# Two more picks ahead of the feed-forward norm, and four other weight halves kept in SBUF

## The edit

The kept halves are other ones. In layer 0 they were the four halves of `W_OUT0` and `W_OUT1` and are now one half each of `GB1`, `W_ATTN`, `W_OUT1` and the third query chunk; in layer 1 they were the four halves of `GB0` and `GB1` and are now one half each of `ZV`, `GB0`, `W_OUT0` and the third query chunk. All of them have 1 MB. The halves that are no longer kept go through `w_ring`. In steps 1 to 3, VectorE takes three more picks before it adds the output projection, ScalarE three more gelus before the root of the norm, and TensorE two more picks before it transposes the normed block; what follows is moved by two picks.

```diff
-KEPT = [[(c, j) for c, j in [(W_OUT0, 0), (W_OUT0, 1), (W_OUT1, 0), (W_OUT1, 1)]],
-        [(c, j) for c, j in [(GB0, 0), (GB0, 1), (GB1, 0), (GB1, 1)]]]
+KEPT = [[(GB1, 0), (W_ATTN, 1), (W_OUT1, 0), (W_QRY0 + 2, 0)],
+        [(ZV, 0), (GB0, 0), (W_OUT0, 0), (W_QRY0 + 2, 0)]]
...
                 project_out(d, 1)
-                v_picks(e, 77, 82)
+                v_picks(e, 77, 84)
                 xf_transposes(d)
-                v_picks(e, 82, 84)
+                v_picks(e, 84, 86)
                 query(d, 0)
-                v_picks(e, 84, 88)
+                v_picks(e, 86, 90)
                 sides(d, 0)
...
-                gelus(e, 64, 70)
+                gelus(e, 64, 69)
                 take_mergedT(d)
-                gelus(e, 70, 76)
+                gelus(e, 69, 79)
                 root()
-                gelus(e, 76, 80)
+                gelus(e, 79, 82)
                 take_xfT(d)
-                gelus(e, 80, 84)
+                gelus(e, 82, 86)
                 take_query(d, 0)
...
                 merge(d)
-                picks(e, 67, 76)
+                picks(e, 67, 79)
                 add_mixer(d)
-                picks(e, 76, 78)
+                picks(e, 79, 81)
                 ffn_norm_end(d)
-                picks(e, 78, 86)
-                route_among(d, 0, e, 86, 2)
-                route_among(d, 1, e, 104, 2)
-                picks(e, 122, ACC_AT)
+                picks(e, 81, 88)
+                route_among(d, 0, e, 88, 2)
+                route_among(d, 1, e, 106, 2)
+                picks(e, 124, ACC_AT)
                 take_acc(e)
```

More of the change, by code:

```diff
@@ L740, in _ @@
                 project_out(d, 1)
-                v_picks(e, 77, 82)
+                v_picks(e, 77, 84)
                 xf_transposes(d)
-                v_picks(e, 82, 84)
+                v_picks(e, 84, 86)
                 query(d, 0)
-                v_picks(e, 84, 88)
+                v_picks(e, 86, 90)
                 sides(d, 0)
-                v_picks(e, 88, 89)
+                v_picks(e, 90, 91)
                 query(d, 1)
-                v_picks(e, 89, 93)
+                v_picks(e, 91, 95)
                 sides(d, 1)
                 query(d, 2)
-                v_picks(e, 93, 98)
+                v_picks(e, 95, 100)
                 query(d, 3)
-                v_picks(e, 98, 102)
+                v_picks(e, 100, 104)
                 sides(d, 2)
                 sides(d, 3)
-                v_picks(e, 102, 106)
+                v_picks(e, 104, 108)
                 if e == 0:
@@ L760, in _ @@
                     spread_gains(LAYER_ROWS, 2)
-                    v_picks(e, 106, 110)
+                    v_picks(e, 108, 112)
                     spread_gains(LAYER_ROWS + 2 * VEC_ROWS, 4)
-                    v_picks(e, 110, PICKS)
+                    v_picks(e, 112, PICKS)
                 elif e == 2:
@@ L766, in _ @@
                     spread_gains(DEPTH * LAYER_ROWS, 2)
-                    v_picks(e, 106, PICKS)
+                    v_picks(e, 108, PICKS)
                 else:
@@ L1022, in _ @@
                 take_attnT(d)
-                gelus(e, 64, 70)
+                gelus(e, 64, 69)
                 take_mergedT(d)
-                gelus(e, 70, 76)
+                gelus(e, 69, 79)
                 root()
-                gelus(e, 76, 80)
+                gelus(e, 79, 82)
                 take_xfT(d)
-                gelus(e, 80, 84)
+                gelus(e, 82, 86)
                 take_query(d, 0)
-                gelus(e, 84, 86)
+                gelus(e, 86, 88)
                 take_sides(d, 0)
-                gelus(e, 86, 88)
+                gelus(e, 88, 90)
                 take_query(d, 1)
-                gelus(e, 88, 92)
+                gelus(e, 90, 94)
                 take_sides(d, 1)
                 take_query(d, 2)
-                gelus(e, 92, 98)
+                gelus(e, 94, 100)
                 take_query(d, 3)
                 gate_exps(d, 0)
-                gelus(e, 98, 102)
+                gelus(e, 100, 104)
                 take_sides(d, 2)
                 take_sides(d, 3)
[L1044 to L1052, removed]
+                gelus(e, 104, 118)
                 gate_exps(d, 1)
@@ L1055, in _ @@
                     take_ln(4, 4)
-                gelus(e, 116, PICKS)
+                gelus(e, 118, PICKS)
             e = STEPS - 1
```

## The computation

```python
def reference(x, ...):
    h = x
    for l in range(DEPTH):                                  # 2 layers
        xn = rms_norm(h, norm_mix_g[l])
        z = xn @ w_in[l]                                    # 1024 -> 3840
        q, k, v, z_gmlp, g_a, g_b = jnp.split(z, SPLIT_POINTS, axis=-1)
        ...
        merged = (jax.nn.sigmoid(g_a) * (attn @ w_attn_branch[l])
                  + jax.nn.sigmoid(g_b) * (spat @ w_gmlp_branch[l]))
        h = h + merged @ w_out[l]
        h = h + peer(rms_norm(h, norm_ffn_g[l]), peer_w_query[l], peer_sub_keys[l], peer_u[l], peer_v[l])
    return rms_norm(h, final_norm_g)

def peer(xn, w_query, sub_keys, u_tab, v_tab):
    ...                                                     # top 16 of 128 x 128 keys, for each of 8 heads
    u = jnp.take(u_tab, et, axis=0)
    h = jax.nn.gelu(jnp.einsum('td,tkd->tk', xt, u), approximate=False)
    v = jnp.take(v_tab, et, axis=0)
    return jnp.einsum('tk,tkd->td', gt * h, v)
```

## Where the time went without the edit

| what | value |
|---|---|
| median of 3 runs | 1651.34 us |
| the profiled execution: its time / its span | 1648.19 us / 1646.4 us |
| mean granted TensorE clock | 0.918 |
| moved by DMA | 665.06 MB, mean 404 GB/s |
| DMA queue of the gathered picks | 536.90 MB in 73,728 packets |
| DMA queue of the weights | 127.29 MB in 20,752 packets |
| busy share: PE / DVE / ACT / POOL | 78% / 70% / 36% / 37% |
| largest part of the chain that ended last | DMA, 42% of the span |

### Its profile

The page is one execution under the profiler, slowest core; times in us unless marked ns, Lnnn a source line. Parts: engine busy times, 40 slices in busy tenths (PEclk is TensorE's granted clock), DMA queues, the critical chain, the costliest instruction groups (busy, mean ns, idle before and its releaser), DMA issues.

```text
span 1646.4 us, 13402 instructions
## 1 busy us (share of the span) xinstructions
PE 1291.0 (78%) x3892; PEld 634.1 (39%) x3892; DVE 1149.8 (70%) x2442; ACT 591.4 (36%) x1701; POOL 611.4 (37%) x523
## 2 busy tenths in 40 slices
PE   8999986888974978789795588888897467576664
PEld 4455633444731433334562243344473122222221
DVE  2228789755788756865579866885569888866566
ACT  2314353523333324633233324552324334333332
POOL 0003323533345322343234532353234544555541
PEclk9999988999988989999799799989999888988997
DMA  9958999999999999999999999999999999999996
GB/s 370 409 222 329 421 421 410 410 422 355 411 422 421 422 422 421 417 421 422 413 421 421 422 421 421 406 370 421 422 421 421 421 422 421 422 421 423 420 423 259
DMA packets 94594, 665.06 MB, mean 404 GB/s; under 512 B 12318, under 2 KB 12346, under 8 KB 14394
## 3 DMA queue, kind: packets, MB, share of 16 engines
q0 software_dynamic: 73728, 536.90, 78.8%
q1 hardware_dynamic: 20752, 127.29, 19.0%
q10 hardware_dynamic: 42, 0.03, 0.0%
HBM read 663.14 MB, written 1.05 MB: 403 GB/s over the span
## 4 chain that ended last, share of the span: by engine, by line
DMA 42%; PE 29%; DVE 17%; ACT 6%; issue 5%; POOL 2%; DVEq 0%; POOLq 0%; ACTq 0%
DMA uv_ring<-in_peer_uv,ids 40%; PE ps L637 11%; PE ps L457 8%; DVE uv_ring L1331 6%; PE ps L593 5%; DVE h L1343 4%; PE ps L552 2%; POOL uv_ring L429 2%; DMA w_ring<-in_w_halves 1%; ACT L909 1%; ACT coef L913 1%; ACT diag L923 1%; ACT turned L841 1%; PE ps L606 1%; ACT L899 1%
## 5 line engine op out<-in xcount | busy, mean ns | idle before, releaser
L637 PE MATMUL ps<-uv_ring,diag 128*128 128x512 f32 x1488 | 773.6, 663 | 279.9 <-ACT diag L923 269.3
L429 POOL DMA_INDIRECT uv_ring<-in_peer_uv,ids x512 | 610.0, 1191 | 1005.2 <-PE ps L637 682.0
L1331 DVE SCALAR_TENSOR_TENSOR uv_ring<-xf,uv_ring 128x1024 f32<-128x1024 f32 x512 | 618.8, 1224 | 309.1 <-DMA uv_ring<-in_peer_uv,ids 302.5
L637 PEld LDWEIGHTS ps<-uv_ring,diag 128*128 128x128 f32 x1488 | 292.0, 208 | 713.4 <-ACT diag L923 375.8
L909 ACT ACTIVATE acts<-dots 128x1 f32<-128x1 f32 x512 | 103.4, 202 | 826.5 <-DVE uv_ring L1331 826.0
L1343 DVE SCALAR_TENSOR_TENSOR h<-uv_ring,coef,h 128x1024 f32<-128x1024 f32 x140 | 179.5, 1282 | 42.3 <-ACT coef L913 42.1
L457 PE MATMUL ps<-w_ring,xT_both 128*128 128x512 f32 (+1 forms) x464 | 197.5, 580 | 10.2 <-ACT xT_both L866 5.6
L913 ACT ACTIVATE coef<-acts,gates 128x1 f32<-128x1 f32 x512 | 150.9, 295 | 16.6
L923 ACT ACTIVATE diag<-ident,coef 128x128 f32<-128x128 f32 x372 | 149.4, 402 | 14.5 <-PE ps L637 2.6
L457 PEld LDWEIGHTS ps<-w_ring,xT_both 128*128 128x128 f32 x464 | 89.7, 196 | 112.4 <-issue 101.0
L593 PEld LDWEIGHTS ps<-xT_both,w_ring 128*128 128x128 f32 x1024 | 116.6, 192 | 6.6 <-issue 5.3
(11 more groups left out here) (142 smaller groups left out, 732.0 us busy)
## 6 DMA issues: line engine op xcount, KB each, us to landing
w_ring<-in_w_halves SPq DMA_DIRECT2D x98, 1024.0 KB, 10.5
w_kept<-in_w_halves SPq DMA_DIRECT2D x8, 1024.0 KB, 15.0
uv_ring<-in_peer_uv,ids POOLq DMA_INDIRECT x512, 17.1
uv_ring<-in_w_halves SPq DMA_DIRECT2D x6, 1024.0 KB, 11.8
w_ring<-in_w_halves SPq DMA_DIRECT2D x8, 512.0 KB, 10.2
keysT<-in_keys_t SPq DMA_DIRECT2D x2, 1024.0 KB, 11.1
h<-in_x SPq DMA_DIRECT2D x2, 512.0 KB, 6.5
out_trunk<-xf SPq DMA_DIRECT2D x2, 512.0 KB, 5.2
```

The source lines that it names most:

```text
L429: pool.indirect_dma_start(out=uv_ring[:, n % RING, :, :].rearrange("p t d -> p (t d)"), out_offset=None, in_=peer_uv, in_offset=bass.Indir ...
L637: mm = pe.matmul(acc[:, j * BANK:(j + 1) * BANK], diag[:, i % DIAGS, :], uv_ring[:, n % RING, 1, j * BANK:(j + 1) * BANK], start=(c == 1), ...
L1331: vec.scalar_tensor_tensor(out=row, in0=xf[n // PICKS % BLOCKS][:, :], scalar=1.0, in1=row, op0=ALU.mult, op1=ALU.mult, accum_out=dots[:, ...
```

## Forecast, written ahead of the run

DMA was taken to bound the kernel from about 130 us. Counting 9 of 12.2 us from the two holes and 1.5 us at the start gave 10.5 us, hence 1641 us, range 1634 to 1649 us.

## Measured

About level: a run takes 0.46% less time than it did.

After the change the kernel takes 1643.97 us (median of 6 runs, 1641.49 to 1645.45), before it 1651.23 us (6 runs, 1649.09 to 1653.05): a ratio of 0.9954 with a 95% interval of 0.9943 to 0.9964, or 7.3 us less. The profiled execution after took 1644.36 us over a span of 1642.6 us. That of before took 1648.19 us, quicker than each of the six, so the two traces differ by 3.8 us only.

The account below looks back on a forecast made before the run.

Parts of the forecast that it names:

- Bound by DMA: From about 130 us until the last slice, nearly every slice moves 421 or 422 GB/s; only idle DMA can be won.
- The hole of step 1: Output projection, 380 to 410 us: 6.3 us lost; extra picks and output halves in the weight ring fill it.
- The hole at the scores of step 3: 1060 to 1080 us: 5.9 us lost; three halves through the ring let 3 MB load, about 7 us.
- The start: 1 MB more on chip before picks begin, step 0's output halves loading at 82 to 124 us: 1.5 us gain.
- The slower side: Step 0's output halves and later norm hold up TensorE and routing; holes only move: 1655 us; chance of slower 0.07.

## Review

### Why the time was predicted well, and the parts of the sum less so

**The main cause.** The kernel got 7.3 us faster because one hole in the DMA work closed: at the output projection and the norm of step 1, 340 to 440 us, DMA had lost 7.4 us against its 422 GB/s (391 GB/s moved), and after the change it loses 1.0 us (418 GB/s). The change has two parts: the pick counts (a pick is one gather of 1 MB) and the kept halves (1 MB of weights each that stay in SBUF for both steps of a layer, while the other halves pass through a ring of four slots). With the new pick counts in this one step, and nothing else changed, the kernel took 1645.52 us against 1652.54 us (ratio 0.9949, interval 0.9931 to 0.9966), the gain of the whole change within its interval. With the new kept halves in layer 1 alone, which leave this hole as it is, it took 1653.31 us (ratio 1.0002).

**Bound by DMA (right).** The prediction held that the kernel moves the same bytes at 421 or 422 GB/s nearly all the time, and that only idle room of DMA can be won. The bytes are the same (663.14 MB read in both pages), and the two traces' stretches add up: 6.4 us less lost in step 1, 3.1 less at the scores of step 3, 0.5 less at 260 to 340 us; 1.6 more at the start, 1.1 more in step 2, 3.1 more in the rest of step 3. That sums to 4.2 us less; the spans differ by 3.8 us, and the rest lies in stretches not listed. The Trainium skill, "DMA: Bandwidth & Descriptors", section "Issuing engines are not separate DMA queues", says that transfers run on the same 16 engines and interleave whichever engine issued them. By that, weights can stand in for gathers; the traces agree: 390 to 400 us moved 423 GB/s where more gathers filled the hole (pick counts alone), and 422 GB/s where weights did (layer 0's kept halves alone).

**The hole of step 1 (right place and mechanism, one error).** It was said that VectorE's and TensorE's waits there take the extra picks, and that output halves back in the weight ring let loads fill the hole. Both happen, but the two were counted on as working together, and each is enough by itself: 1645.86 us with the picks alone, 1645.26 us with the kept halves alone, 1643.2 us with layer 0's kept halves alone (ratios 0.9959, 0.9948 and 0.9943, intervals of about 0.0016 to either side, which overlap). Before, for 58 us no weight half was asked for, and at the end of this no gather for 8.3 us. The picks put eight gathers where there were four (379 to 396 us); the halves put three weight loads ahead, at 359, 362 and 374 us. Between 380 and 410 us 6.3 us x 422 GB/s = 2.7 MB were short. Between 355 and 410 us DMA moved 18.55 MB of gathered rows and 1.96 MB of weights before, 21.06 and 2.05 MB with the picks alone, 17.88 and 5.24 MB with layer 0's kept halves alone: each remedy brings 2.6 MB, the one in picks, the other in weights. With both it is 18.83 and 4.33 MB, so the weights fill the hole, and the picks bring no gathers forward: three are issued between 380 and 396 us, as DMA is full, and VectorE waits 18.3 us for gathered rows between 360 and 412 us instead of 7.6 us for the projection.

**The hole at the scores of step 3 (wrong).** The step was: three halves of GB0 and GB1 in the weight ring let 3 MB load in the hole at 1060 to 1080 us, and with the hole of step 1 that gives 9 of 12.2 us. Layer 1's halves alone gave nothing (ratio 1.0002). The loads come too early: with the change the last of them is asked for at 1054 us and the next at 1116 us, and the stall of the gathers before 1072.5 us lies in between. Weight loads and the gather after the stall, in the trace after:

```profile
1032.77 21.40 SPq L332 DMA_DIRECT2D w_ring<-in_w_halves  x3
...
1072.53 0.94 POOL L429 DMA_INDIRECT uv_ring<-in_peer_uv,ids  x1 [9.47 <-PE ps L637]
...
1116.43 3.76 SPq L332 DMA_DIRECT2D w_ring<-in_w_halves  x2
```

Of the 2.29 MB of weights that moved between 1040 and 1090 us, 0.49 MB fell between 1060 and 1080 us, into the hole. Before, the stretch without a load was longer (1023 to 1117 us), but it is still there. With layer 1's halves alone 3.15 MB of weights moved between 1040 and 1090 us, and 15.61 MB of gathered rows instead of 18.25. What the whole change wins there, 6.6 us lost going to 3.5, comes in part with layer 1's old list too (5.0 us with layer 0's halves alone, in which no weights moved there); whether the rest is the new list's is not shown. And it is given back: step 3 is the last with weights, and with halves of its output projection and its queries now kept, seven weight loads are left between 1132 and 1213 us where there were nine; 1130 to 1300 us loses 3.4 us where it lost 0.3. All three traces with layer 1's new list lose 2.3 to 4.2 us there, the four with its old one 0.3 to 0.5 us.

**The start (wrong, small).** A gain of 1.5 us was counted, because 1 MB more is on chip before the picks begin. The output halves of step 0 did move into 82 to 124 us (221 to 260 GB/s), but up to 170 us the trace after loses 36.5 us and that of before 34.9 us; the other runs lie at 35.8 to 37.3 us whatever they keep, so nothing shows. The first gather is issued at 138.5 to 138.6 us in the three traces with layer 0's new list and at 135.0 to 137.3 us in the five with the old or swapped one. Why is not settled: the delay is there when TensorE ends the sixth projection of step 0, at 63 us (59.6 to 61.9 us in the five), before a kept half has been used.

**The slower side.** The prediction's other way out, holes that only move and 1655 us, is not what this change does, but it is real: with the two old lists exchanged, the holes moved behind the halves that were now kept together, and the kernel took 1661.93 us against 1653.52 us (ratio 1.006, interval 1.0042 to 1.0077).

**The sum.** Predicted were 10.5 us and 1641 us, measured 7.3 us and 1643.97 us, inside the range of 1634 to 1649 us. The hole of step 1, 6.3 us by the rows of before, is nearly the whole of it, and was won in full where only 9 of 12.2 us of the two holes were counted. No gain shows for the terms for layer 1 and for the start. That the total lies in the range is thus in part luck: terms counted too high and one counted too low partly cancel.

### What to carry to other kernels

Where DMA is full nearly everywhere, list the stretches where it is not, with their loss in us, and see for each which queues had work outstanding; the hole filled here had all of them empty, so refilling either was enough, and the two remedies didn't add. Be wary of keeping in SBUF several transfers that follow one another: here their use freed no slot, and nothing was asked for behind them for 58 to 124 us; but check that the loads so moved fall into the stall itself and aren't missed where they were. Try the parts of a change alone: here layer 0's kept halves, or the picks of one step, give all that the whole change gives.

### What the runs showed that was not expected

- The size of one hole varies between executions of what is the same program up to there: 340 to 440 us lost 7.4 us in the trace of before and 10.9 us with layer 1's kept halves alone. So a single trace can under-read a gain: 3.8 us between two spans, 7.3 us between the medians.
- A lower TensorE clock did not keep the hole from being filled: between 390 and 400 us the mean granted clock was 0.55 of full speed after, near the lower of its two levels (1.2 and 2.4 GHz), and 0.69 before, with DMA at 419 and 252 GB/s. In the 10 us ahead TensorE was busy for 4.24 us after and 5.94 us before. Over the run TensorE was busy 1298.2 us instead of 1291.0, in a shorter span.
